# Hybrid decoder step: RMS scales by Ln and Exp on ScalarE, layer-norm rows over two PSUM banks, x restored tile by tile on GpSimd

## What was changed

Each norm's scale is made on ScalarE as Exp(-0.5 * Ln(mean + eps)); the Sqrt and the reciprocal on VectorE go. In layer norm the shift and the inverse deviation lie in the two banks of `s`, the mean in those of `r`, so that one instruction takes all 544 columns (in the last layer the shift stays as it was). x is restored on GpSimd only behind the last head, one tile at a time, and VectorE waits for each tile; the low parts of one slot come between tiles 1 and 2. The layer norm's own Sqrt and small reciprocal (128x5) stay.

```diff
 def b_pool
-    b_filled(pool, k, "s", "duo", PAIRS - 1, DUOS - 1)
-    pool.tensor_tensor(k.xT[:, 0:6, :], k.xh[:, 0:6, :], k.xl[:, 0:6, :], ALU.add).then_inc(sem["x_back"], 1)
     pool.wait_ge(sem["b_head"], PAIRS)
-    pool.tensor_tensor(k.xT[:, 6:8, :], k.xh[:, 6:8, :], k.xl[:, 6:8, :], ALU.add).then_inc(sem["x_back"], 1)
-    low_parts(pool, k, SLOT_B + 34, 7)
+    for i in range(KT):
+        pool.tensor_tensor(k.xT[:, i, :], k.xh[:, i, :], k.xl[:, i, :], ALU.add).then_inc(sem["x_back"], 1)
+        if i == 1:
+            low_parts(pool, k, SLOT_B + 34, 1)
+    low_parts(pool, k, SLOT_B + 35, 6)
 def b_scalar
-    def roots(u, part):
+    def scales(u, part):
         b_filled(act, k, "s", "norm", u, part)
-        step = act.activation(k.rsb[:, 0:SEQ], k.s[:, 0, :], ACT.Sqrt, bias=k.eps[:], scale=float(D // P))
-        if part:
-            step = act.activation(k.rsb[:, SEQ:SEQ + 2 * NS], k.s[:, 1, 0:2 * NS], ACT.Sqrt, bias=k.eps[:], scale=float(D // P))
-        step.then_inc(b_read(k, "s", "norm", u, part), 1)
+        width = SEQ + 2 * NS if part else SEQ
+        means = k.s[:].rearrange("p b c -> p (b c)")[:, 0:width]
+        act.activation(k.rsb[:, 0:width], means, ACT.Ln, bias=k.eps[:], scale=float(D // P)).then_inc(b_read(k, "s", "norm", u, part), 1)
+        b_was_read(act, k, "s", "norm", u, part)
+        act.activation(k.rsb[:, 0:width], k.rsb[:, 0:width], ACT.Exp, scale=-0.5).then_inc(sem["o_scale"], 1)
 def b_vector, normalise
-        b_was_read(dve, k, "s", "norm", u, part)
-        used = slice(0, SEQ + 2 * NS if part else SEQ)
-        chain(dve.reciprocal(k.rsb[:, used], k.rsb[:, used]))
+        dve.wait_ge(sem["o_scale"], 2 * u + part + 1)
...
-    dve.wait_ge(sem["x_back"], 2)
     out_vector(dve, k, s0 + 32, u0 + 32, 1)
 def c_scalar (the same in layer 2, once)
-    chain(act.activation(k.rs[:, 0:SEQ], k.s[:, 0, :], ACT.Sqrt, bias=k.eps[:], scale=D / INNER))
-    act.activation(k.rs[:, SEQ:T], k.s[:, 1, 0:NS], ACT.Sqrt, bias=k.eps[:], scale=D / INNER).then_inc(sem["c_rms"], 1)
+    chain(act.activation(k.rs[:], k.s[:].rearrange("p a t -> p (a t)")[:, 0:T], ACT.Ln, bias=k.eps[:], scale=D / INNER))
+    act.activation(k.rs[:], k.rs[:], ACT.Exp, scale=-0.5).then_inc(sem["c_rms"], 1)
 def c_vector
-    chain(dve.reciprocal(k.rs[:], k.rs[:]))
 def out_vector
         if m < KT - 1:
             await_slot(dve, k, s + m)
+            if layer == 1:
+                dve.wait_ge(k.sem["x_back"], m + 1)
             evacuate(m, slice(HALF, T))
 def ln_vector
-        dve.tensor_tensor(x[:, :, 0:SEQ], x[:, :, 0:SEQ], k.s[:, 1:2, :].broadcast_to([P, 2, SEQ]), ALU.subtract)
-        dve.tensor_tensor(x[:, :, SEQ:T], x[:, :, SEQ:T], k.r[:, 1:2, 0:NS].broadcast_to([P, 2, NS]),
-                          ALU.subtract).then_inc(sem["ln_z"], 1)
+        dve.tensor_tensor(x, x, row_of(k.r).unsqueeze(1).broadcast_to([P, 2, T]), ALU.subtract).then_inc(sem["ln_z"], 1)
...
-        dve.scalar_tensor_tensor(k.xT[:, i, 0:SEQ], k.xT[:, i, 0:SEQ], g, k.s[:, 0, :], ALU.mult, ALU.mult)
-        dve.scalar_tensor_tensor(k.xT[:, i, SEQ:T], k.xT[:, i, SEQ:T], g, k.r[:, 0, 0:NS], ALU.mult, ALU.mult).then_inc(sem["ln_norm"], 1)
+        dve.scalar_tensor_tensor(k.xT[:, i, :], k.xT[:, i, :], g, row_of(k.s), ALU.mult, ALU.mult).then_inc(sem["ln_norm"], 1)
```

More of the change, by code:

```diff
@@ L138, in allocate @@
         q_made0 q_made1 k_made0 k_made1 v_made0 v_made1 qs_made p_made x_back k_landed0 k_landed1 v_landed0 v_landed1 tok_ready kv_out tgb_ready pm_ready w_ready sm_ready
-        c_ready o_squared b_head
+        c_ready o_squared o_scale b_head
         cum_ready block_rows c_params c_taps c_consts dt_raw adt_ready a_exp dec_in dt_made st_landed st_ready st_out hout_ready hp_out
@@ L1276, in b_scalar @@
         if p.norm:
-            roots(*p.norm)
+            scales(*p.norm)
         if n == 1 and p.unit:
@@ L2133, in stage @@
                     split(49)
-                    act.wait_ge(sem["x_back"], 3)
+                    act.wait_ge(sem["x_back"], KT + 1)
                     for lo in (0, 4):
@@ L2441, with row_of @@
 SHIFT_TILES = 2
+def row_of(bank):
+    return bank[:].rearrange("p a t -> p (a t)")[:, 0:T]
 def ln_shift(pe, k, layer):
@@ L2457, in ln_shift @@
     pe.matmul(k.s[:, 0, :], k.ones_d[:], k.xsum[:, 0:SEQ], start=True, stop=True)
-    pe.matmul(k.r[:, 0, 0:NS], k.ones_d[:], k.xsum[:, SEQ:T], start=True, stop=True).then_inc(sem["ln_shift"], 1)
+    rest = k.r[:, 0, 0:NS] if layer == k.last else k.s[:, 1, 0:NS]
+    pe.matmul(rest, k.ones_d[:], k.xsum[:, SEQ:T], start=True, stop=True).then_inc(sem["ln_shift"], 1)
 def out_tensor(pe, k, s, u, layer, first=1):
@@ L2529, in ln_tensor @@
         if not last:
-            mm = pe.matmul(k.s[:, 1, cols], k.ones_d[:], k.xsum[:, cols], start=True, stop=True)
+            mm = pe.matmul(k.r[:, 0, cols], k.ones_d[:], k.xsum[:, cols], start=True, stop=True)
             if part == 1:
@@ L2540, in ln_tensor @@
     at = P - NS
-    pe.matmul(k.r[:, 0, 0:NS], k.lns[at:P, 15 + QB:16 + QB].broadcast_to([NS, P]), k.ident[at:P, at:P],
+    pe.matmul(k.s[:, 1, 0:NS], k.lns[at:P, 15 + QB:16 + QB].broadcast_to([NS, P]), k.ident[at:P, at:P],
               start=True, stop=True).then_inc(sem["ln_rows"], 1)
@@ L2600, in ln_scalar, with centre @@
         act.activation(k.xT[:, i, :], k.xT[:, i, :], ACT.Identity, bias=bias).then_inc(sem["ln_x"], 1)
-def centre(dve, k, x, cols):
-    for c, shift in ((slice(cols.start, min(cols.stop, SEQ)), k.s[:, 0, cols.start:min(cols.stop, SEQ)]),
-                     (slice(SEQ, cols.stop), k.r[:, 0, 0:NS])):
+def centre(dve, k, layer, x, cols):
+    pieces = [(cols, row_of(k.s)[:, cols])]
+    if layer == k.last:
+        pieces = [(slice(cols.start, min(cols.stop, SEQ)), k.s[:, 0, cols.start:min(cols.stop, SEQ)]),
+                  (slice(SEQ, cols.stop), k.r[:, 0, 0:NS])]
+    for c, shift in pieces:
         if c.start < c.stop:
@@ L2633, in centre_tile @@
     every = slice(0, T)
-    centre(dve, k, k.xT[:, m, :], every)
+    centre(dve, k, layer, k.xT[:, m, :], every)
     if m >= 2:
@@ L2643, in centre_last @@
     m, n = KT - 1, KT - 1 if cols.start else KT
-    centre(dve, k, k.xT[:, m, :], cols)
+    centre(dve, k, layer, k.xT[:, m, :], cols)
     if cols.start:
@@ L2681, in out_vector @@
             dve.wait_ge(k.sem["out_high"], layer + 1)
+            if layer == 1:
+                dve.wait_ge(k.sem["x_back"], KT)
             evacuate(m, slice(HALF, T))
```

## The program it belongs to

```python
def layer_norm(x, g, b):
    mu = jnp.mean(xf, -1, keepdims=True)
    var = jnp.mean(jnp.square(xf - mu), -1, keepdims=True)
    return (xf - mu) * lax.rsqrt(var + EPS) * g + b

def rms_norm(x, w):
    return xf * lax.rsqrt(jnp.mean(xf * xf, -1, keepdims=True) + EPS) * w

def diff_attn_output(o, gate, lam_init, subln_w, out_w):      # layer 1
    o = rms_norm(o, subln_w) * (1.0 - lam_init)               # per head, 8 heads
    return (o.reshape(bsz, t, ATT_W) * jax.nn.silu(gate)) @ out_w

y = rms_norm(y * jax.nn.silu(z), norm_w)                      # layer 2, once, 2048 wide
return y @ out_w
```

## Baseline

| What | Value |
|---|---|
| time, median of 3 runs (lowest to highest) | 1607.5 us (1604.62 to 1611.54) |
| the profiled execution: time, span | 1609.25 us, 1607.5 us |
| busy TensorE, VectorE, ScalarE, GpSimd | 1449.2, 1010.8, 719.2, 604.3 us |
| TensorE busy from 360 to 600 us (attention) | 229.54 of 240 us, granted clock 1.00 |
| TensorE busy from 676 to 704 us, and from 704 to 724 us | 16.52 of 28 us at clock 0.78, 13.66 of 20 us at 0.67 |
| TensorE's wait for the last normalised head (L1133 for g, L1434) | 4.1 us, once |
| Sqrt of 128x512 on ScalarE (L1267); its table load | 0.69 us; 1.28 us, 8 times |
| GpSimd: x restored for tiles 6 and 7 (L966, at 720.4 us) | 2.51 us |
| GpSimd: low parts of one output slot (L172 x4, at 724.67 us) | 2.81 us |
| TensorE starts output slots 2 and 3 (L197) at | 728.2 and 735.2 us |

### Profiler output for the unedited kernel

How to read it: one execution, slowest core, us unless ns; L and a number is a source line. 1 busy time by engine, 2 the same in 40 slices (tenths; PEclk the granted TensorE clock), 3 DMA queues, 4 the chain that set the end, 5 groups by cost and what they waited for, 6 DMA issues and landing times.

```text
span 1607.5 us, 33454 instructions
## 1 busy us (share of the span) xinstructions
PE 1449.2 (90%) x12546; PEld 1317.7 (82%) x12546; DVE 1010.8 (63%) x2168; ACT 719.2 (45%) x1399; POOL 604.3 (38%) x722
## 2 busy tenths in 40 slices
PE   5999879999999987959899999999998789899985
PEld 4998779888888875749789888988987689799875
DVE  4467571456655666565748778877977454646756
ACT  1567242443444343412525455454644322367732
POOL 2465433222222210125424435444544445346631
PEclk6999879999999998969779999999999699899998
DMA  3322132667667666523122324323333132223221
GB/s 116 85 71 83 56 103 85 202 211 216 204 194 234 187 208 199 152 79 84 40 80 56 107 57 122 106 69 110 106 104 88 43 95 88 92 58 85 70 70 56
DMA packets 282536, 179.71 MB, mean 112 GB/s; under 512 B 18906, under 2 KB 280826, under 8 KB 282376
## 3 DMA queue, kind: packets, MB, share of 16 engines
q1 hardware_dynamic: 282376, 177.58, 37.5%
HBM read 160.67 MB, written 16.86 MB: 110 GB/s over the span
## 4 chain that ended last, share of the span: by engine, by line
PE 54%; DVE 26%; ACT 6%; issue 6%; SPq 3%; DMA 2%; POOL 1%; ACTq 0%; DVEq 0%; POOLq 0%
PE proj L197 7%; PE proj L1752 7%; PE proj_lo L1752 6%; PE proj_lo L197 6%; PE proj L985 4%; PE proj_lo L985 3%; DVE conv L2242 3%; PE r L996 3%; PE x L1080 2%; DVE rms L1418 2%; DVE m L2271 1%; DVE st L2341 1%; DVE m L2287 1%; POOL w_low L172 1%; PE s L1008 1%
## 5 line engine op out<-in xcount | busy, mean ns | idle before, releaser
L172 POOL TENSOR_TENSOR w_low<-w_raw,w_high 128x256 fp32r<-128x256 f32 x608 | 520.0, 886 | 882.3 <-ACT w_high L163 882.3
L163 ACT ACTIVATE w_high<-w_raw 128x1024 fp32r<-128x1024 f32 x152 | 160.4, 1055 | 140.0 <-PE proj_lo L1752 52.2
L1752 PE MATMUL proj<-xh,w_high 128*128 128x288 f32 x440 | 137.7, 313 | 0.0
L1752 PE MATMUL proj<-xl,w_high 128*128 128x288 f32 x440 | 132.9, 302 | 0.0
L1752 PE MATMUL proj<-xh,w_low 128*128 128x288 f32 x440 | 132.4, 301 | 0.0
L1752 PE MATMUL proj_lo<-xh,w_high 128*128 128x256 f32 x440 | 128.8, 293 | 0.0
L1752 PE MATMUL proj_lo<-xl,w_high 128*128 128x256 f32 x440 | 125.6, 285 | 0.0
L1752 PE MATMUL proj_lo<-xh,w_low 128*128 128x256 f32 x440 | 124.5, 283 | 0.0
L1752 PEld LDWEIGHTS proj_lo<-xh,w_high 128*128 128x128 f32 x440 | 84.8, 193 | 11.7 <-issue 11.7
L1752 PEld LDWEIGHTS proj<-xh,w_high 128*128 128x128 f32 x440 | 86.0, 196 | 2.6 <-issue 1.5
L1752 PEld LDWEIGHTS proj<-xh,w_low 128*128 128x128 f32 x440 | 85.9, 195 | 0.0
(11 more groups left out here) (477 smaller groups left out, 4401.2 us busy)
## 6 DMA issues: line engine op xcount, KB each, us to landing
k_pages<-in_cache_k SPq DMA_DIRECT2D x256, 128.0 KB, 2.6
v_pages<-in_cache_v SPq DMA_DIRECT2D x256, 128.0 KB, 2.3
w_raw<-in_c_in_w SPq DMA_DIRECT2D x48, 512.0 KB, 3.9
w_raw<-in_a_in_w SPq DMA_DIRECT2D x32, 512.0 KB, 4.0
w_raw<-in_b_in_w SPq DMA_DIRECT2D x32, 512.0 KB, 4.3
w_raw<-in_a_out_w SPq DMA_DIRECT2D x16, 512.0 KB, 3.9
st<-in_state_ssd_h SPq DMA_DIRECT2D x16, 512.0 KB, 4.8
out_ssd_h_sample<-st SPq DMA_DIRECT2D x16, 512.0 KB, 6.1
```

The source lines that it names most:

```text
L163: act.activation(k.wh[par][:], k.raw[par][:], ACT.Copy).then_inc(k.sem["w_hi"], 1)
L172: step = pool.tensor_tensor(k.wl[par][:, tiles, :], k.raw[par][:, tiles, :], k.wh[par][:, tiles, :], ALU.subtract)
L1752: mm = pe.matmul(out, w[par][:, i, :], x[:, i, cols], start=first and opens and i == 0 and n == 0, stop=last and i == KT - 1 and n == 2, s ...
```

## Expected

TensorE, nearly full in attention, was taken as the bound; VectorE's norm mattered only where TensorE waits. 5 + 11 + 3 + 5 - 2 = 22 us, and a little for the clock, gave 1584 us, range 1571 to 1596.

## Measured

New time over old: 0.9899, so faster.

The changed kernel takes 1592.16 us (median of 4, 1584.42 to 1595.41) against 1606.95 us (1604.62 to 1611.54): the ratio is 0.9899, interval 0.9871 to 0.9926, so 1.0% faster. The profiled execution took 1594.33 us, its span is 1592.6 us.

A forecast was written before the change was run, and what follows sets the result against it.

The forecast's parts named there:

- Five norms: First five attention norms: TensorE's 5.9 us of waits for the VectorE copy queued behind the norm nearly vanish, about 5 us gained.
- Sixth and seventh norm: Behind these norms TensorE waits 12.8 us; without the reciprocal and, in the seventh, the GpSimd collision, 11 us are gained.
- Last head: Serial chain in the last attention head: 3.7 us of reciprocal less 0.7 for the extra ScalarE activation, 3 us gained.
- Layer norm: Instructions of 742 and 242 ns become one of about 790, eight times in three layers, plus the mean: 5 us gained.
- The output slot: Six restores of about 1.2 us stand ahead of slot 3's low parts, ending near 737.4, wanted at 735.2: 2 us lost.
- The clock: TensorE's clock, which fell to 0.67 behind the long waits: a little gained on top of the sum, without a number.
- The second layer's norm: The layer-2 norm was said to have slack; no gain from it was counted in the sum.

## Looking back

### Why the prediction was near, and which terms of it failed

**The outcome and its main cause.** 1584 us were predicted, 1571 to 1596; 1592.16 were measured. The gain comes from taking the norm's reciprocals off VectorE, and the restore of x behind the last head gives a third of it back. With the scales alone the kernel took 1587.5 us against 1606.3; with the layer-norm rows as well and the restore left as it was, 1584.4; with the whole change, 1592.2; and with the whole change but each output slot's low parts ahead of the later restores, 1583.9. The last two differ by one order on GpSimd's queue. Each had four runs that spread over 11 us, so the 8.3 us are rough; their traces differ by 7.7 us in the output projection. The late restore in the change's order, put into the kernel with the scales alone, cost 8.6 us there, and the time rose from 1587.5 to 1596.2.

In the two profiled executions the terms of the sum come to 6.8, 10.1, 1.9, 3.2 and, for the clock, 4.3 us gained, and 8.2 lost, 18.1 in all. The span fell by 14.9; the other 3.2 went before the attention layer and behind the start of the next mixer, where apart from layer norm and the second layer's norm the change leaves the instructions alone. That the time lies in the range is in part luck: the output slot was underpriced by 6 us, and the clock gave back 4.3 that had no number in the sum.

**Five norms, predicted 5 us from TensorE's waits of 5.9: too little.** With the scales alone each norm moved what follows it by 1.57 to 1.75 us, 8.2 of the 9.0 by which the trace was ahead behind the fifth. In the changed kernel's profile each norm moved it by as much, 1.57 to 1.76 us, but only 6.8 were left behind the fifth: TensorE waited 1.4 us for key pages, where the kernel before had hardly waited (0.3). The sum had no term for transfers that come up when compute gets shorter. The listed wait (5.9 us in five, 1.2 each) gave the order of size, not the size.

**Sixth and seventh norm, predicted 11: 10.1 measured (3.7 and 6.4).** The reason given for the seventh, that GpSimd's long add and VectorE's tensor_scalar exclude each other, held. The other half, that the reciprocal's time leaves this period as well, did not. In the kernel before the add began at 687.65 us for 7.07, and the tensor_scalar that began at 687.84 ended at 695.00, 0.28 behind it. With only the restore moved, that instruction took 0.43 us and the stage was 6.3 us shorter, as good as all of the 6.4. There TensorE still waited 1.8 us behind the norm; with the reciprocal gone as well it waited 2.4 us for ScalarE instead. A copy of keys on ScalarE came right behind the Sqrt in the kernel before (Sqrt at 676.57 us, copy at 677.15); in the changed one Exp and its load stand between (load at 667.57 us, Exp at 668.87, copy at 669.40). So the prediction was wrong that the extra work on ScalarE is hidden but for the last head. With the restore left and only the reciprocals gone, the norm was over in time and the next tensor_scalar of that size, 0.48 us else, took 5.57. The Trainium skill, "SBUF — State Buffer", section "SBUF: two separate sides", says that GpSimd shares one pair of ports, as an exclusive lock, with those VectorE instructions that run in a two-port mode or read two inputs from SBUF; whichever starts first holds it for the whole instruction, and the other is fully blocked. The two durations here, 7.16 and 5.57 us, both ending 0.28 us behind the add, agree.

**Last head, predicted 3 us: 1.9 measured.** The term left out the table load. Ln and Exp did not share a table: in the chain of the last head Ln ends at 697.04 us, Exp's load takes 1.28 us and Exp follows at 698.36. So 3.75 us of reciprocal became 0.68 of Exp and 1.28 of load, 1.8 us less. The other seven norms have the same load; it showed on TensorE's waits in the seventh (2.4 us, above). The Trainium skill, "ScalarE: Activation LUTs", section "Table sets: the hidden batching unit", lists one set that holds both, so that Ln then Exp costs one load; this kernel got two per norm, 16 in all, and the measurement decides. Four other kernels with the same Ln and Exp gained 3.9 to 4.1 us in this stage. Most of the difference is TensorE's clock: the product of the cached value pages (64 matmuls) took 3.60 us in the kernel before and 3.50 in the changed one, at about half clock, and 1.93 or 1.94 in those four, at full clock.

**Layer norm, predicted 5 us: 3.2 measured, 1.07 in each of three layers.** The term added the mean durations of two instructions, 742 and 242 ns. Back to back they overlap: at 774.26, 774.93 and 775.09 us three of them start, so a pair takes 0.83 us, not 0.98; two of those that replace it take 1.39 us from the first start to the next instruction, 0.70 each. 0.13 us by eight tiles is the 1.07. Whoever sums a chain must use starts.

**The output slot, predicted 2 us lost: this is the step that failed.** The place was right, the size was not: between the last head and the layer-norm means the kernel took 58.32 us instead of 50.14, 8.2 more, where TensorE waited 5.3 us for slot 3's low parts. The six restores took 8.39 us, not 7.07; slot 3's own low parts behind them took 4.29 (717.77 to 722.06 us), not 2.81; and TensorE was ready 0.5 us earlier after the last head. That makes the 2 us into 5.3. Two parts had no term. The first half of slot 3 took 5.35 us where the next took 3.20: the granted clock was 0.60 from 722 to 727.4 us and 1.00 from 727.5 us, after 5.4 us without a matmul. And the last sums for the layer-norm means took 1.2 us longer, at a clock of 0.50 from 757.1 us. With the parts put ahead of the later restores slot 3 began on time and took 3.27 us, and 7.7 of the 8.2 us were gone.

**The clock, predicted "a little".** It came as one of the larger terms, and not steadily. At the start of the next mixer the stage of 56.57 us was 4.3 us shorter in the changed kernel, 2.5 with the scales alone, 0.1 with the scales and the late restore, and 1.7 longer with the parts first; the granted clock over the 60 us from the end of layer norm was 0.91, 0.89, 0.83 and 0.80, against 0.83 before. The matmuls are the same in all, and the stage's length times its own granted clock is 46 to 47 us in each (an estimate from these profiles: 56.57 us at 0.82 before, 52.31 at 0.90 changed, 58.26 at 0.79 with the parts first). So single profiles of these kernels differ in this stage by more than the edits explain. Whether the clock also makes the changed kernel's four runs spread over 11 us isn't shown: the run of 1594.33 us had a mean clock of 0.940, that of 1584.42 us 0.937.

**What stays open.** Moving the restore without the stall should bank the 5 us of the moved collision, and by time it did not: 1583.9 us against 1584.4 with the restore as before. In the profiles the seventh stage banks 3.6 of it (4.9 us gained against 1.3), and the rest of that execution, the slowest of its four, loses it. With four runs each the two times are known to some 5 us, so they don't settle it. Where the six adds waited for the last prompt weights, TensorE's wait fell from 8.0 to 2.9 us, and 2.1 us of that went in the product of the value pages, which ran at half clock (3.60 us instead of 1.94); the time was 1585.6. Whether half clock follows from this order or falls by chance wasn't settled. The second layer's norm, changed likewise, showed no effect: that stage moved by under 0.5 us in 542, with it (-0.45) as without it (-0.32).

### What to carry to other kernels

Before work is moved on a helper engine, list its queue behind the new place in order, with the time at which each consumer wants its item: here six restores of which five were not yet wanted stood ahead of the one item TensorE needed, and they cost 8 of 22 us. A stall on TensorE should be priced with the matmuls that follow it at the lower clock, and a saving with the wait that comes next, which may be a transfer. Add up a chain by starts, not by mean durations, and ask of any pair of activations whether each loads a table and what stands behind them on ScalarE.

### What the runs showed of the hardware that was not expected

- A VectorE tensor_scalar of 128x512 between SBUF tiles is held to the end of a GpSimd add that began before it (7.16 and 5.57 us instead of 0.43 and 0.48). Removing the one collision moved it to the next instruction of that kind. Not all are held: with the restore as before, two tensor_scalars of 128x1 began within the same add (674.96 and 675.28 us) and took 0.21 us each. Where six single adds followed the last prompt weights, a tensor_tensor of 128x1 that began within one of them took 1.25 us instead of 0.15.
- GpSimd's restore of one tile took 1.18 us in a long add of six (7.07 us). As a single add it took about 1.34, beside the output projection as well as right behind the last prompt weights (six in 7.79 us). In the changed kernel one of the six took 1.84, beside a VectorE add of 128x544, which makes most of the rest to 8.39 us.
- Equal matmuls differed by 1.9 times with the granted clock: the page product of 64 matmuls took 3.60 or 1.94 us. In the kernel before the clock stood at 0.50, the lower level of 1.2 GHz, from 699 to 703 us, behind a wait of 8.57 us, while TensorE was busy 3.9 of those 4 us.
